# Five norms of a two-block transformer kernel, transposed and drained in halves of 256 tokens

## The chip, the cores and the metric

One Trainium2 chip, of which the kernel uses one core. The metric is the device time of one execution in microseconds (us). Three executions of the kernel before took 1539.36, 1539.92 and 1539.93 us. Engines: PE is TensorE's matrix products, PEld its weight loads, DVE is VectorE, ACT ScalarE, POOL GpSimd, and SP the engine that issues most DMAs.

## The reference

512 tokens of width 1024 go through two blocks, in float32, with 256 context tokens beside the second.

```python
def first_block(x, ...):
    hn = rms_norm(x, norm1_g)
    proj = hn @ w_in                       # 2304 columns: q, k, v of two attentions
    ...                                    # head norms, rope, two attentions
    mixed = concatenate([rms_norm(out_a, outa_norm_g), rms_norm(out_b, outb_norm_g)])
    x = x + mixed @ w_out
    x = x + conv_ffn(rms_norm(x, norm2_g), w_up, conv_w, conv_b, w_down)   # D_FF = 2816, width 3

def second_block(x, c, ctx, ...):
    sh1, sc1, g1, sh2, sc2, g2 = split(silu(c) @ w_ada + b_ada)            # the same for the context
    hx = rms_norm_2(x, norm1) * (1 + sc1) + sh1
    hc = rms_norm_2(ctx, norm1) * (1 + csc1) + csh1
    zx, xbc_x, dt_x, qx, kx, vx = split_projection(hx @ w_in)              # likewise hc @ w_in
    ...                                    # SSD scan in both directions, windowed attention
    x = x + g1 * (concatenate([ssd_x, attn_x]) @ w_out)
    h2 = rms_norm_2(x, norm2) * (1 + sc2) + sh2
    x = x + g2 * hier_moe(h2, ...)         # 32 experts, the best two per token, width 512
    return rms_norm_2(x, norm_final)
```

## The kernel before, in words

Every engine has one queue of instructions, written out by hand; an engine runs its queue in order and waits on counters ("steps") that another engine ticks. The eight banks of PSUM are handed out in a fixed round, in the order of `banks.plan`; a user of a bank waits until the bank's last reader is done. Weights come in units of 128 by 2048 numbers into slots of a ring; SP issues the load of a unit when the products on the slot's last unit are done (`grown`).

**Products.** A float32 product is made of three products of rounded parts: high by high, high by low, low by high. For weights ScalarE copies the high part (`high_part`, L1046) and VectorE subtracts it to get the low part (`low_part`, L1904). `grow` (L1405 records each product) takes the rows of a weight unit by unit and adds to up to eight banks, one for each side (tile of 128 tokens, 512 columns) of the output.

**Norms.** `norm(name)` stands once on each of three engines. ScalarE sums the squares of each tile of 128 tokens (L1094) and takes the root (L1038); VectorE takes the reciprocal (L1930) and scales the tile into `xn` (L1932); TensorE transposes the 4 tiles in 32 blocks of 128 by 128 (`tr`, L1408) into eight banks, bank j holding row block j of 1024 for all 512 tokens; ScalarE drains each bank to `hT_high` (L1116), with gain and shift, and VectorE the rest to `hT_low` (L1950, for norm1_2 L1947 and L1948). Then the products follow, each waiting for its row (`hT_row`). The norms meant here are mix1 (ahead of w_out), norm2 (ahead of w_up), context and norm1_2 (ahead of the second w_in, whose first columns k, v, dt are called w_kvd, the next z and q w_zq), mix2 (ahead of the second w_out) and norm2_2 (ahead of the experts). Products of the identity whose result nobody reads (`unread`, the fillers) stand in TensorE's queue ahead of the first transpose and of the last one:

```python
            UNREAD = {"mix1": (12, 5), "norm2": (4, 4), "context": (6, 3), "norm1_2": (4, 12), "mix2": (9, 7),
                      "norm2_2": (11, 7)}
```

**First stage.** w_in is multiplied in five column groups c, each in two halves of the rows (two units). A projection (c, tile t) is copied and squared by ScalarE (L1141, L1142), its head norms and rope are done on VectorE (L1987 to L2023), and its heads are transposed by TensorE (`heads_transposed`), which stands in TensorE's queue one or two tiles' products behind. ScalarE makes the high part of the next group's first unit ahead of tile 0 of a group.

**FFN.** 22 units f of w_up give 256 columns each (a gate and a value half gv); ScalarE and VectorE do the convolution (L1228, L2118, L2120), gelu and product, one unit behind. Behind the last unit `hidden_high(0)`, `hidden_low(0)`, the modulation's gains (`mod_gain`) and the context norm follow, then w_down.

**w_kvd.** Six outputs of 272 columns, four of tokens and two of context, copied on VectorE (L2151) behind the low part of w_zq's first unit. TensorE's next step are the modulation's gate rows (`ada_rows(6)`, ADA_GATES), which take the banks of these outputs.

**End.** The 32 experts run in pairs; results are spread to the tokens by products of four tiles, added by VectorE (L2448); ScalarE sums squares for the final norm (L1397), VectorE scales each tile by root and gain (L2498), and SP stores the four tiles.

Of the kernel before, what the change touches and what calls it, by code (L numbers as in the profile page):

```python
# [9 lines left out]
ALU = mybir.AluOpType  # L10
# [115 lines left out]
class Banks:  # L126
# [3 lines left out]
    def __init__(self, banks, sems):  # L130
        self.banks, self.sems, self.order, self.at = banks, sems, [], {}
        self.opened = 0

    def plan(self, key, freed):
        self.at[key] = len(self.order)
        self.order.append((key, freed))

    def open(self, pe, key):
        n = self.at[key]
        assert n == self.opened, (key, n, self.opened)  # L140
        self.opened += 1
        if n >= 8:
            steps, step = self.order[n - 8][1]
            steps.wait(pe, step)
        return self.banks[n % 8]

    def close(self, ins, key):
        ins.then_inc(self.sems[self.at[key] % 8], 1)

    def filled(self, eng, key):  # L150
        n = self.at[key]
        eng.wait_ge(self.sems[n % 8], n // 8 + 1)
        return self.banks[n % 8]
# [3 lines left out]
def two_blocks(nc, consts_d, rope1_d, dist_d, h_d, inp, out):  # L157
    ctx = ExitStack()
    with ctx:
# [77 lines left out]
        hid_high = hT_high[:, 0:4, :].rearrange("p (b f) n -> p b f n", b=2)  # L237
        hid_low = hT_high[:, 4:8, :].rearrange("p (b f) n -> p b f n", b=2)
# [86 lines left out]
        dist_in = [sem(f"dist_in{h}") for h in range(H)]  # L325
# [32 lines left out]
        hT_act = steps("hT_by_act", [k for s in NORMS for k in halves(s) if k[1] % 2 == 0 or s in SPLIT_NORMS])  # L358
        hT_dve = steps("hT_by_dve", [k for s in NORMS for k in halves(s) if k[1] % 2 == 1 or s in SPLIT_NORMS])

        def hT_step(k):
            return hT_act if k[1] % 2 == 0 and k[0] not in SPLIT_NORMS else hT_dve
# [66 lines left out]
        GROWN = {"w_out": (KT // 2, ("out1", TT - 1, 1)), "w_down": (ND, ("down", TT - 1, 1)), "w_kvd": (2, ("kvd", AT - 1)),  # L429
# [27 lines left out]
        kvd_copied = steps("kv_dt_copied", range(AT))  # L457
# [74 lines left out]

        plan_norm("norm1")
        for c in range(5):
            for n in range(4 * c, 4 * c + 4):
                banks.plan(("proj", n), (pj_ready, n) if n < 16 else (v_tail, n - 16))
                if n % 2 and n >= 4:
                    banks.plan(("qkT", 4 * c - 2 + n % 4 // 2), (qk_drained, 4 * c - 2 + n % 4 // 2))
            if c < 4:
                for n in range(4 * c, 4 * c + 2):  # L540
                    banks.plan(("qkT", n), (qk_drained, n))
# [12 lines left out]
        plan_norm("mix1")  # L554
        for k in SIDES:
            banks.plan(("out1",) + k, (x1, k))
        plan_norm("norm2")
        for f in range(FT):
            for g in range(2):
# [3 lines left out]
        plan_norm("context")  # L563
        for k in SIDES:
            banks.plan(("down",) + k, (x2, k))
        plan_norm("norm1_2")
        for t in range(AT):
            banks.plan(("kvd", t), (kvd_copied, t))
# [40 lines left out]
        plan_norm("mix2")  # L609
        for k in SIDES:  # L610
            banks.plan(("out2",) + k, (x3, k))
# [114 lines left out]
        final_y = steps("final_y", range(TT))  # L726
# [9 lines left out]
        LAST_PIECES = [(E // 2 - 1, t) for t in range(TT)]  # L736
# [125 lines left out]
        def _(sp):  # L862
            for key, place, width, parts, _ in UNITS:
# [26 lines left out]
                if key == ("w_up", 2):  # L890
                    banks.filled(sp, ("hT", "norm2", KT - 1))
# [43 lines left out]
            for t in range(TT):  # L935
                final_y.wait(sp, t)
                sp.dma_start(out[0, t * P:(t + 1) * P, :], normed_out[:, t, :]).then_inc(stored, 16)
            sp.wait_ge(stored, 16 * TT)
# [3 lines left out]
        def _(pool):  # L942
# [3 lines left out]
            for h in range(H):  # L946
                pool.dma_start(dists[h], dist_d[h]).then_inc(dist_in[h], 16)
# [72 lines left out]
            with pool.If(later_n > 0):  # L1020
                with pool.Fori(0, later_n) as i:
                    pool.wait_ge(piece_added, held(pool, TT * i + ALL_PIECES))
                    g.tensor_copy(late[:, 0:1], C("slot")[:, bass.ds(i + E, 1)])
                    g.tensor_copy(late[:, 1:2], place_weight[:, bass.ds(i + E, 1)]).then_inc(late_ready, 1)
                    gather(i + E, i + E, 0, i + E)
            g.memset(warm[:, 6:7], 0)
# [3 lines left out]
        def _(act):  # L1030
# [41 lines left out]
            def hidden_high(i):  # L1072

                hidden.wait(act, 2 * i + 1)
                if i >= 2:
                    products(act, ("w_down", i - 2))
                else:
                    banks.filled(act, ("up", FT - 1, 1))
                hid_high_ready.tick(s.activation(hid_high[:, i % 2, :, :], hid[:, 2 * i:2 * i + 2, :], ACT.Copy), i)
# [19 lines left out]

            def norm_drains(name):  # L1100
                gain = NORMS[name][-1]
                for k in halves(name):
                    if k[1] % 2 == 0 or name in SPLIT_NORMS:
                        j = k[1]
                        bank = banks.filled(act, ("hT",) + k)
                        dst = hTc[:, j, :] if name == "context" else (hT_high if name in SPLIT_NORMS else hT)[:, j, :]
                        if name == "norm1_2" and j % 2 == 1:

                            if j >= 3:
                                hT_dve.wait(act, (name, j - 2))  # L1110
                            sc, sh = gain(j)
                            act_chain.link(act, s.activation(conv_g[:, 1, :], bank[:, :], ACT.Identity, scale=sc, bias=sh))
                            hT_act.tick(s.activation(dst, conv_g[:, 1, :], ACT.Copy), k)
                            continue
                        sc, sh = gain(j)
                        hT_act.tick(s.activation(dst, bank[:, 0:dst.shape[1]], ACT.Identity, scale=sc, bias=sh), k)  # L1116
# [8 lines left out]
            for n in range(18):  # L1125
                if n < 16:
                    c, t = PROJ[n]
                    if t == 0:
# [13 lines left out]
                    pj_ready.tick(s.activation(sq[:, n % 2, :], bank[:, :], ACT.Square, scale=by_row), n)  # L1142
                    head_summed.wait(act, n)
# [18 lines left out]
                if n < 16 and n % TT == TT - 1:  # L1162
                    high_part("w_in", 2 * (n // TT) + 3)
# [48 lines left out]
            norm_drains("mix1")  # L1212
# [3 lines left out]
            norm("norm2", lambda t: x1.wait(act, (t, 1)), lambda: high_part("w_up", 0))  # L1216

            for f in range(FT + 1):
                if f < FT:
                    high_part(*SPLITS[SPLIT_AT["w_up", f] + 1])  # L1220
                    if f == FT // 2:
                        norm_tiles("context", lambda t: act.wait_ge(ctx_in, 16))
                    for gv in range(2):
# [13 lines left out]
            hidden_high(0)  # L1237
            mod_done.wait(act, "first")
            norm_drains("context")
# [7 lines left out]
            norm("norm1_2", lambda t: x2.wait(act, (t, 1)), lambda: high_part("w_kvd", 1))  # L1247
# [98 lines left out]
            norm_drains("mix2")  # L1346
            for i in range(1, KT // 2):
# [42 lines left out]
            with act.If(later_n > 0):  # L1390
                with act.Fori(0, later_n) as i:
                    expert(i + E, 0, i + E)
                    result_high(i + E, 0, TT * i + ALL_PIECES)
            s.activation(warm[:, 5:6], eps, ACT.Sqrt)
            for t in range(TT):
# [3 lines left out]
                rooted.tick(root(roots[:, t:t + 1], sums[:, t:t + 1], D), ("final", t))  # L1399

        @block.tensor
        def _(pe):
# [11 lines left out]
            UNREAD = {"mix1": (12, 5), "norm2": (4, 4), "context": (6, 3), "norm1_2": (4, 12), "mix2": (9, 7),  # L1415
# [1112 lines left out]
```

## Time and profile before

| | |
|---|---|
| median of 3 runs | 1539.92 us (1539.36 to 1539.93) |
| profiled execution, its own time | 1540.29 us |
| its span, first to last instruction | 1538.5 us |
| mean granted clock of TensorE | 0.985 |
| PE busy | 95% of the span |
| DVE, ACT, POOL busy | 58%, 34%, 6% |
| HBM traffic over the span | 205 GB/s |

The page gives the busy time of each engine, the chain of work that ended last and the costliest groups; the trace behind it has each instruction with its start, its duration and, in brackets, the idle time of its engine just before it and what ended that.
### The profile page before, as it was taken

Reading aid. Unit: us, or ns where it says so; the run is one execution under the profiler, and the core shown is the slowest. Engines: PE = TensorE matmul, PEld = TensorE weight load, DVE = VectorE, ACT = ScalarE, POOL = GpSimd, SP = SyncE. Lnnn points to the kernel's source line nnn. Section 1 sums busy time; section 2 is a strip of 40 time slices with the busy share of each in tenths; the row PEclk is TensorE's granted clock in tenths of the full one; section 3 lists DMA queues with packets and bytes.
Section 4 is the critical chain, followed back from the end, with each engine's and each line's share of the span. In section 5 each row is a group of like instructions: output and inputs, shape, how many; then the busy total and the mean of one; then the engine's idle time right before and its main releaser. Section 6 shows DMA issues by size and latency. Waiting matters only on the chain.

```text
span 1538.5 us, 20723 instructions
## 1 busy us (share of the span) xinstructions
PE 1464.0 (95%) x7998; PEld 1011.3 (66%) x7998; DVE 888.9 (58%) x1573; ACT 529.4 (34%) x949; POOL 99.5 (6%) x133
## 2 busy tenths in 40 slices
PE   7999999999999999999999898989999999999996
PEld 6887668888888878887887677874434434444333
DVE  4756884558787667764575685553444444444435
ACT  5455773443443332242334785211111101111102
POOL 0001000000000000001003331001010001000100
PEclk9999999999999999999999999999999999999998
DMA  8123011254544257704022102468999999999994
GB/s 264 55 83 124 2 56 28 70 176 140 148 128 127 89 175 269 255 15 137 28 82 70 41 30 113 179 269 351 392 405 413 405 411 402 407 398 403 401 417 167
DMA packets 113595, 312.59 MB, mean 203 GB/s; under 512 B 14127, under 2 KB 65743, under 8 KB 91995
## 3 DMA queue, kind: packets, MB, share of 16 engines
q1 hardware_dynamic: 109987, 303.30, 53.2%
q0 software_dynamic: 3200, 7.87, 1.6%
q8 instruction: 65, 1.06, 0.3%
q14 instruction: 31, 0.25, 0.0%
q10 hardware_dynamic: 312, 0.10, 0.0%
HBM read 311.18 MB, written 4.25 MB: 205 GB/s over the span
## 4 chain that ended last, share of the span: by engine, by line
PE 83%; DVE 6%; DMA 4%; ACT 3%; issue 2%; SPq 2%; POOL 0%; DVEq 0%; POOLq 0%; ACTq 0%
PE bank L1405 75%; PE bank L1408 7%; DMA arena<-in_w_up 3%; SPq L887 1%; DVE hTc L2428 1%; ACT arena L1334 0%; SPq L884 0%; DVE hT L2439 0%; DVE ring L2254 0%; DVE x_res L2317 0%; DVE xn L2316 0%; DVE arena L2498 0%; ACT hT_high L1116 0%; ACT early_up L1319 0%; ACT weights_high L1046 0%
## 5 line engine op out<-in xcount | busy, mean ns | idle before, releaser
L1405 PE MATMUL bank<-weights_high,hT_high 128*128 128x512 f32 (+2 forms) x736 | 256.0, 386 | 7.1 <-DVE hT_low L1950 2.9
L1405 PE MATMUL bank<-weights_low,hT_high 128*128 128x512 f32 (+2 forms) x560 | 213.3, 381 | 0.0
L1904 DVE TENSOR_TENSOR weights_low<-ring,weights_high 128x2048 fp32r<-128x2048 f32 (+2 forms) x59 | 131.1, 2222 | 131.0 <-ACT weights_high L1046 130.1
L1046 ACT ACTIVATE weights_high<-ring 128x2048 fp32r<-128x2048 f32 (+2 forms) x59 | 109.6, 1858 | 189.3 <-PE bank L1405 154.5
L1405 PE MATMUL bank<-hT_high,weights_high 128*128 128x512 f32 x416 | 163.8, 394 | 0.8 <-DVE hT_low L1950 0.8
L1405 PEld LDWEIGHTS bank<-weights_high,hT_high 128*128 128x128 f32 x736 | 139.9, 190 | 34.1 <-issue 8.2
L1405 PE MATMUL bank<-hT_high,weights_low 128*128 128x512 f32 x416 | 161.9, 389 | 0.0
L1405 PE MATMUL bank<-hT_low,weights_high 128*128 128x512 f32 x416 | 161.9, 389 | 0.0
L2428 DVE TENSOR_TENSOR hTc<-bank,mod_gain 128x512 f32<-128x512 f32 x32 | 22.1, 691 | 187.2 <-PE bank L1408 187.2
L1405 PE MATMUL bank<-ring,hTc 128*64 128x512 f32 (+1 forms) x544 | 121.0, 583 | 0.0
L1405 PEld LDWEIGHTS bank<-weights_low,hT_high 128*128 128x128 f32 x560 | 106.8, 191 | 19.4 <-issue 0.2
L1405 PE MATMUL bank<-arena,hTc 128*64 128x512 f32 x480 | 106.0, 593 | 2.5 <-DMA arena<-in_w_up 2.5
L1372 ACT ACTIVATE hTc<-bank 128x512 f32<-128x512 f32 x32 | 19.1, 597 | 216.2 <-PE bank L1405 216.2
L1405 PEld LDWEIGHTS bank<-hT_high,weights_high 128*128 128x128 f32 x416 | 78.1, 188 | 20.2 <-issue 3.4
L1405 PEld LDWEIGHTS bank<-hT_high,weights_low 128*128 128x128 f32 x416 | 78.1, 188 | 16.4
L1405 PEld LDWEIGHTS bank<-hT_low,weights_high 128*128 128x128 f32 x416 | 78.1, 188 | 16.0
L1405 PEld LDWEIGHTS bank<-ring,hTc 128*64 128x64 f32 (+1 forms) x544 | 41.4, 140 | 71.1 <-issue 69.9
L1405 PE MATMUL bank<-ring,hT 128*64 128x512 f32 x256 | 68.6, 686 | 18.3 <-DVE hT L2439 18.3
L1384 ACT ACTIVATE expert_y_high<-arena 128x512 fp32r<-128x512 f32 x32 | 20.2, 631 | 189.6 <-DVE arena L2462 189.6
L1405 PE MATMUL bank<-weights_high,hT_low 128*128 128x512 f32 (+1 forms) x224 | 85.3, 381 | 0.0
L1228 ACT ACTIVATE arena<-bank,convw 128x512 f32<-128x512 f32 x44 | 34.3, 779 | 145.5 <-PE bank L1405 145.5
L1405 PEld LDWEIGHTS bank<-arena,hTc 128*64 128x64 f32 x480 | 34.6, 137 | 70.8 <-issue 70.5
(343 smaller groups left out, 2410.3 us busy)
## 6 DMA issues: line engine op xcount, KB each, us to landing
arena<-in_w_down SPq DMA_DIRECT2D x16, 2048.0 KB, 15.7
ring<-in_w_gate SPq DMA_DIRECT2D x32, 1024.0 KB, 12.3
ring<-in_w_up SPq DMA_DIRECT2D x32, 1024.0 KB, 15.6
ring<-in_w_down SPq DMA_DIRECT2D x16, 2048.0 KB
arena<-in_w_gate SPq DMA_DIRECT2D x30, 1024.0 KB, 14.3
arena<-in_w_up SPq DMA_DIRECT2D x30, 1024.0 KB, 16.4
xn<-in_w_ada SPq DMA_DIRECT2D x48, 512.0 KB, 4.7
ring<-in_w_up SPq DMA_DIRECT2D x44, 512.0 KB, 5.1
```

Of the source, the lines that this page charges most:

```text
L887: sp.dma_start(dst, src).then_inc(more_in, 16)
L1046: high_ready.tick(s.activation(part_view(w_high, key), raw_view(key), ACT.Copy), k)
L1228: tap_mid.tick(s.activation((conv_g, conv_v)[gv][:, f % 2, :], bank[:, :], ACT.Identity, scale=convw[:, 44 + ch:45 + ch], bias=convw[:, 13 ...
L1372: s.activation(gu[:, par, :], ps[1][:, :], ACT.Copy).then_inc(gu_ready, 1)
L1384: s.activation(y_high[:, place, :], y_scaled, ACT.Copy).then_inc(y_high_ready, 1)
L1405: return nc.tensor.matmul(o, lhsT, rhs, start=start, stop=stop)
L1408: return nc.tensor.transpose(o, i, ident[0:n, 0:n])
L1904: low_ready.tick(v.tensor_tensor(part_view(w_low, key), raw_view(key), part_view(w_high, key), ALU.subtract), k)
L2428: v.tensor_tensor(xT[:, par, :, :], ps[0][:, :].rearrange("p (j n) -> p j n", j=KT), wide(mod_gain[:, 2, :], BLK), ALU.mult).then_inc(xt_s ...
```

## The change: norms in halves, and what moves with them

Mix1, norm2, norm1_2 and mix2 (IN_HALVES) are transposed and drained in two halves of 256 tokens. A half takes four banks, each with two row blocks j of 256 tokens. The first half of norm2 and of norm1_2 is transposed between outputs 5, 6 and 7 of the last pass of the products ahead; the second half of all four stands among the products behind. w_out and the second w_out take their first two units for tokens 0 to 255, then (after the transposes) for tokens 256 to 511, then go on as before; units 0 and 1 of w_up are done for the first half and then for the second; w_kvd starts with the context's outputs. Their fillers go, but for 10 of mix1 and 6 of mix2. The context norm, with two row blocks in a bank, stands ahead of the last unit of w_up, and hidden part 0 is made at unit 12. In the first stage a table (HEADS_AFTER) puts the transposes of heads later, the high part of unit 2 goes behind the copy and square of projection 0, and a second table (HIGH_AFTER) places the odd units' parts. At the end the last expert pair's products of the first of the two experts go ahead of the second's result, GpSimd and ScalarE do tile 0's final norm, and the last tile is scaled and stored in two halves. VectorE's adds alternate with the scalings of norm2 and norm1_2.

```diff
+        SPLIT = 256
+        IN_HALVES = SPLIT_NORMS[1:]
+        HEADS_AFTER = {(1, 0, 0): 0, (1, 0, 2): 1, (1, 1, 1): 2, (1, 1, 3): 3, (2, 0, 1): 4, (2, 0, 3): 5, (2, 1, 0): 6,
+                       (2, 1, 2): 7, (2, 1, 3): 8, (3, 0, 0): 9, (3, 0, 1): 10, (3, 0, 3): 11, (3, 1, 2): 12, (3, 1, 3): 13,
+                       (4, 0, 1): 14, (4, 0, 3): 15}
+        HIGH_AFTER = {1: 3, 5: 5, 10: 7, 15: 9}
...
-        GROWN = {..., "w_kvd": (2, ("kvd", AT - 1)),
+        GROWN = {..., "w_kvd": (2, ("kvd", TT - 1)),
...
+        KVD_ORDER = [*XC, *XT]
...
+            def half_drained(name, half, rows=range(KT)):
+                cols = slice(half * SPLIT, half * SPLIT + SPLIT)
+                for j in rows:
...
+                    hT_act.tick(s.activation(dst, src, ACT.Identity, scale=sc, bias=sh), (name, half, j))
...
-                    if t == 0:
+                    if t == 0 and c:
                         high_part("w_in", 2 * c + 2)
...
+                    if n == 0:
+                        high_part("w_in", 2)
...
+                    if f == FT // 2 + 1:
+                        hidden_high(0)
+                    if f == FT - 1:
+                        mod_done.wait(act, "first")
+                        norm_drains("context")
...
-            UNREAD = {"mix1": (12, 5), "norm2": (4, 4), "context": (6, 3), "norm1_2": (4, 12), "mix2": (9, 7),
-                      "norm2_2": (11, 7)}
+            UNREAD = {"norm2_2": (11, 7)}
...
+            def half_transposed(name, half, fill=0):
+                opened = half_opened(name, half)
+                unread(opened[0], fill)
+                for t in (2 * half, 2 * half + 1):
+                    tile_transposed(name, t, opened)
...
+            def by_halves(name):
+                a, b, ready = range(4), range(4, 8), [half_ready(name, half) for half in range(2)]
+                return [(0, a, ready[:1]), (1, a, ready[:1]), (0, b, ready[1:]), (1, b, ready[1:]), (2, range(8), ready),
+                        (3, range(8), ready)]
+
+            def first_half_after(name):
+                opened = []
+                def first():
+                    opened.extend(half_opened(name, 0))
+                    tile_transposed(name, 0, opened)
+                return {5: first, 6: lambda: tile_transposed(name, 1, opened)}
...
-            norm("mix1")
-            grow("w_out", sides("out1"), two_rows, fresh="mix1")
-            norm("norm2")
+            half_transposed("mix1", 0, 10)
+            grow("w_out", sides("out1"), two_rows, order=by_halves("mix1"), between={1: lambda: half_transposed("mix1", 1)},
+                 then=first_half_after("norm2"))
...
+            up_products(0, first, opened0, False)
+            half_transposed("norm2", 1)
+            opened1 = up_opened(1)
+            up_products(1, first, opened1, False)
+            up_products(0, second, opened0, True)
+            up_products(1, second, opened1, True)
...
+                 order=[(0, range(0, 2), ctx_rows), (0, range(2, 4), a), (1, range(0, 2), ctx_rows), (1, range(2, 4), a),
+                        (0, range(4, 6), b), (1, range(4, 6), b)], between={2: lambda: half_transposed("norm1_2", 1)})
...
-            norm("mix2")
-            grow("w_out2", sides("out2"), two_rows, fresh="mix2")
+            half_transposed("mix2", 0, 6)
+            grow("w_out2", sides("out2"), two_rows, order=by_halves("mix2"), between={1: lambda: half_transposed("mix2", 1)})
...
+            def added_and_scaled(added, out_key, name):
+                for t, n in SIDES:
...
+                    added.tick(v.tensor_tensor(side, bank[:, :], side, ALU.add), (t, n))
+                    if t and n:
+                        norm_tiles(name, [t - 1])
+                norm_tiles(name, [TT - 1])
...
+            final_gained.tick(g.tensor_tensor(normed_out[:, 0, :], x[:, 0, :], final_gain, ALU.mult), 0)
```

## Rows read from the trace of the kernel before

**Rows 1.** The page: busy time of the engines; chain that ended last.

```profile
PE 1464.0 (95%) x7998; PEld 1011.3 (66%) x7998; DVE 888.9 (58%) x1573; ACT 529.4 (34%) x949; POOL 99.5 (6%) x133
...
PE 83%; DVE 6%; DMA 4%; ACT 3%; issue 2%; SPq 2%; POOL 0%; DVEq 0%; POOLq 0%; ACTq 0%
```

**Rows 2.** TensorE's waits by releaser: total us, count, mean us.

```profile
PE bank L1405 <- DVE hT L2439: 19.6, 17, 1.2
```

**Rows 3.** Windows: us, busy of PE, PEld, DVE, ACT, POOL; clock, DMA share, GB/s.

```profile
38.00:42.10 4.10, 4.10 (x12) 3.43 (x13) 3.60 (x8) 1.45 (x3) 0.00 (x0) 0.50 0.00 0
...
291.20:298.60 7.40, 5.81 (x49) 5.44 (x49) 7.00 (x12) 5.64 (x8) 0.00 (x0) 1.00 0.00 0
...
542.90:549.50 6.60, 4.19 (x35) 3.83 (x34) 5.04 (x10) 3.56 (x6) 0.00 (x0) 1.00 0.70 265
...
680.40:683.80 3.40, 3.40 (x17) 3.40 (x16) 3.15 (x5) 2.75 (x5) 0.00 (x0) 0.50 0.02 5
...
946.60:950.00 3.40, 3.40 (x9) 2.64 (x9) 3.40 (x7) 3.01 (x3) 0.00 (x0) 0.50 0.65 270
1117.63:1128.15 10.52, 10.52 (x49) 3.43 (x49) 2.54 (x4) 0.63 (x1) 0.45 (x1) 1.00 1.03 413
1147.43:1159.65 12.22, 12.22 (x49) 3.84 (x49) 2.54 (x4) 0.63 (x1) 0.45 (x1) 0.86 1.03 412
```

**Rows 4.** TensorE's timeline: start, us, line, operation; prices of products and transposes.

```profile
119.02 0.28 PE L1405 MATMUL bank<-weights_low,hT_high 128*128 128x256 f32 x1
...
120.94 0.28 PE L1405 MATMUL bank<-weights_high,hT_low_a 128*128 128x256 f32 x1
...
286.05 0.39 PE L1405 MATMUL bank<-weights_low,hT_high 128*128 128x512 f32 x1
...
291.03 0.39 PE L1405 MATMUL bank<-weights_high,hT_low 128*128 128x512 f32 x1
...
293.15 3.69 PE L1408 MATMUL bank<-const,xn 128*128 128x128 f32 x31 [0.84 <-DVE xn L1932]
```

**Rows 5.** Timelines of ScalarE, VectorE and TensorE in the first stage.

```profile
28.80 1.92 ACT L1046 ACTIVATE weights_high<-ring 128x2048 fp32r<-128x2048 f32 x1 [4.12 <-DMA route_w<-in_w_expert]
...
33.03 0.68 DVE L1987 TENSOR_REDUCE head_sum<-arena 128x8 f32<-128x512 f32 x1
...
38.00 1.09 PE L1408 MATMUL bank<-const,arena 128*128 128x128 f32 x4 [4.96 <-DVE arena L2023]
```

**Rows 6.** TensorE's timeline: first product behind mix1, norm1_2, the gates, mix2.

```profile
247.62 0.47 PE L1405 MATMUL bank<-weights_high,hT_high 128*128 128x512 f32 x1 [0.70 <-DVE hT_low L1950]
...
679.86 0.36 PE L1405 MATMUL bank<-weights_high,hT_high 128*128 128x272 f32 x1 [2.19 <-DVE hT_low L1948]
...
705.10 0.80 PE L1405 MATMUL bank<-weights_high,hT_high 128*128 128x512 f32 x1
...
946.35 0.55 PE L1405 MATMUL bank<-weights_high,hT_high 128*128 128x512 f32 x1 [2.20 <-DVE hT_low L1950]
```

**Rows 7.** VectorE's timeline: low rows of mix2.

```profile
944.69 5.35 DVE L1950 SCALAR_TENSOR_TENSOR hT_low<-bank,gains,hT_high 128x512 fp32r<-128x512 f32 x8
```

**Rows 8.** SP's issue of w_zq; VectorE's low part and copies behind it.

```profile
691.42 19.80 SPq L881 DMA_DIRECT2D ring<-in_w_in  x8
...
698.30 2.29 DVE L1904 TENSOR_TENSOR weights_low<-ring,weights_high 128x2048 fp32r<-128x2048 f32 x1 [14.10 <-ACT weights_high L1046]
700.51 2.17 DVE L2151 COPY arena<-bank 128x272 f32<-128x272 f32 x6
```

**Rows 9.** VectorE's timeline at the end of the kernel.

```profile
1524.75 5.07 DVE L2448 TENSOR_TENSOR x_res<-bank,x_res 128x512 f32<-128x512 f32 x8 [1.30 <-PE bank L1405]
...
1534.10 1.28 DVE L2498 SCALAR_TENSOR_TENSOR arena<-x_res,rstd,xn 128x1024 f32<-128x1024 f32 x1
```

**Rows 10.** GpSimd's and VectorE's timelines about 921 us.

```profile
920.89 1.27 POOL L998 TENSOR_TENSOR xn<-xn,arena 128x512 f32<-128x512 f32 x1
...
921.56 0.62 DVE L2261 TENSOR_TENSOR nmin<-win_min 128x1 f32<-128x1 f32 x1
```

More of the change, by code:

```diff
@@ L890, in _ @@
                 if key == ("w_up", 2):
-                    banks.filled(sp, ("hT", "norm2", KT - 1))
+                    banks.filled(sp, ("hT", "norm2", 1, KT // 2 - 1))
                 if key[0] == "w_up":
@@ L1596, in _ @@
                         if f == gv == 0:
[L1597 to L1600 removed]
+                            hT_dve.wait(pe, ("norm2", tokens.start // SPLIT, j))
+                        for n, (a, b) in enumerate(pairs(wh[:, j, cs], wl[:, j, cs], hT_high[:, j, tokens], hT_low[:, j, tokens])):
+                            last = mm(opened[gv][:, tokens], a, b, j == n == 0, j == KT - 1 and n == 2)
@@ L1613, in context @@
+            grow("w_down", sides("down", hidden_parts), two_rows, lambda i: hid_low_ready.wait(pe, i),
+                 then=first_half_after("norm1_2"))
             def context(t):
                 return lambda i, j: (hTc[:, j, t * P:(t + 1) * P],)
-            grow("w_kvd", [(("kvd", t), (0, 272), token_parts(t) if t < TT else context(t - TT)) for t in range(AT)],
-                 lambda i: range(4 * i, 4 * i + 4), fresh="norm1_2")
+            ctx_rows, a, b = [lambda j: hT_row("context", j)], [half_ready("norm1_2", 0)], [half_ready("norm1_2", 1)]
@@ L1862, in pair_piece, with last_part @@
                 piece(n, t, [2 * pair % 4, 2 * pair % 4 + 1], 2 * pair + 2, n - 1 if n >= 2 else None)
+            def last_part(t, place, part, added=None):
+                if added is not None:
+                    pe.wait_ge(piece_added, added)
+                for half in range(2):
+                    rows = slice(half * BLK, half * BLK + BLK)
+                    last = mm(ps[LAST_BANKS[t] + half][:, :], spread[rows, place, t * P:(t + 1) * P],
+                              (y_high, y_low)[part][rows, place, :], place == 2 and part == 0, place == 3 and part == 1)
+                return last
             unread(ps[0], 13)
@@ L2142, in _ @@
             low_part("w_kvd", 0)
-            for t, n in SIDES:
-                bank = banks.filled(dve, ("down", t, n))
-                side = x[:, t, n * 512:(n + 1) * 512]
-                x2.tick(v.tensor_tensor(side, bank[:, :], side, ALU.add), (t, n))
-            norm("norm1_2", lambda: low_part("w_kvd", 1))
+            added_and_scaled(x2, "down", "norm1_2")
+            half_drained("norm1_2", 0)
+            low_part("w_kvd", 1)
+            half_drained("norm1_2", 1)
             low_part("w_zq", 0)
-            for t in range(AT):
+            for t in KVD_ORDER:
                 bank = banks.filled(dve, ("kvd", t))
```

451 lines of the change are left out of this document (286 added, 165 removed).

## Prediction, made before the change was run

> **What bounds the kernel now.** I read the page first: its busy line and the chain of work that ended last [rows 1]. TensorE is busy 95% of the span and carries 83% of the chain, so an edit is worth what it takes out of TensorE's own order: waits, filler products, transposes, and stretches at the low clock. Then TensorE's waits by releaser: the largest group, 19.6 us in 17 waits of 1.2, lies among the experts and is not touched [rows 2]. Then windows around the norms, read for the granted clock [rows 3]. After the wait of the first stage the clock stands at 0.50 (1.2 GHz) for 4 us; through norm2 and the context norm, whose waits are mostly covered by filler products, it stays at 1.00 (2.4 GHz); after norm1_2 and mix2, which have fillers too but end in an empty wait of 2.2 us [rows 6], it stands at 0.50 for 3.4 us each, which loses 1.7 each. Last I read the engines' timelines for the price of one product and for the first product behind each norm. 512 columns take (291.03−286.05)/22 = 0.226 us, 256 columns (120.94−119.02)/16 = 0.120, a transpose at most 3.69/31 = 0.119, so 16 take about 1.85 [rows 4].
>
> **The sum** is made against the profiled execution, 1540.29 us (span 1538.5 and 1.79 around it). That is 0.37 above the median 1539.92, and the result is brought down by 0.37. Clock times are those of the trace before. Less than 0.2% (3.1 us) can't be told from no change in this kernel. Plus is gain.
>
> **First stage, +5.7 (5.0 to 6.4).** ScalarE starts a high part at 28.80, and copies and squares projection 0 only behind it; VectorE's head sum follows its own low part at 33.03; TensorE, whose next step is the transposes of heads 0, waits to 38.00 (4.96 us) [rows 5] and then works at 0.50 for 4.1 us, which loses 2.0 [rows 3]. The two sets of 12 products around these transposes and the transposes themselves are 5.9 us of work, so all of it ends near 33.0 + 5.0 + 2.0 + 5.9 = 45.9. After the change copy and square (0.6 each) stand ahead of the high part: that runs from about 29.95 to 31.85, the low part to 34.2, and the head chain, 4.97 us in the trace (33.03 to 38.00), ends near 39.0, since the head sum stays behind the low part on VectorE. By the new table TensorE does both sets of products first, from 33.0 to 38.4, waits 0.6, and is through at 39.5. That is 6.3, less 0.5 for a stall where a later projection waits for a copied predecessor. The other heads come one or two sets (2.7 to 5.4 us) later than before and the odd parts of w_in are not needed sooner, so none is late; a second stall like the first, or none, makes the bounds.
>
> **mix1, +0.6 (0 to 1.2).** Before, the first product starts at 247.62 [rows 6]. After: fillers to 242.0, 16 transposes to 243.8, two high rows, two low rows. Rows of 256 columns are not in the trace: VectorE's low row of 512 takes 5.35/8 = 0.67 [rows 7], so half of one costs between 0.33 and 0.67; I take 0.41, nearest to the copy of 272 columns, 2.17/6 = 0.36 [rows 8]. Products start at 245.2: +2.4. The 16 transposes of the second half now stand among the products: −1.85. Their rows are hidden behind four outputs' products; the wait of 1.4 left ahead of the first product has no filler, and is as short as those of rows 2.
>
> **norm2, −3.1 (−3.8 to −1.0).** Before, the window from the last product of w_out to the first of w_up is 7.2 us [rows 3], and units 0 and 1 are 96 products of 512, 21.7 us: 28.9. After: transposes of tiles 0 and 1 among the last outputs, 1.85; then, with no filler, the last add, the scaling of tile 2, root and scaling of tile 3, and the first low row: 3.8; 16 more transposes, 1.85; and 192 products of 256, 23.0. That is 30.5, −1.6. The empty wait of 3.8 is longer than those that left 0.50 behind them [rows 3, 6], so I add a low stretch, −1.5. The Trainium skill, "TensorE: Matmul & The Clock Gate", section "Back-to-back issue gap", gives an isolated gap of N/2.4 + 2.5 ns; by that the split would cost 192 × 0.109 − 96 × 0.216 = 0.2 us, an estimate, and the whole sum would be 1.1 better. The rows differ from it and I go by them.
>
> **Context norm, +4.6 (3.6 to 5.0).** Before, it takes TensorE 6.6 us [rows 3], because VectorE makes the gains of the modulation only behind the last conv work. After, the norm stands ahead of unit 21, whose 48 products of 0.226, 10.9 us, cover the drains; only its 16 transposes stay, 1.85, which makes 4.75; 0.15 goes for the first product of w_down. What is hidden now is unit 21's own work on ScalarE and VectorE, by the first products of w_down, whose first hidden part is already made at unit 12. If the second hidden part were late there, it would cost 1 us: the low bound.
>
> **norm1_2, −2.1 (−4.0 to +0.6).** Before, products start at 679.86, and w_zq's at 705.10 [rows 6]. After, two tile transposes come ahead of w_down's last output, which ends near 671.2; the context's products of w_kvd, which need no token, fill to 674.7; an empty wait follows to 677.6, when low rows 0 to 3 are there; then come the halves, with 16 transposes between. But a weight's slot comes free later: the first part of w_kvd is finished only with tokens 2 and 3, by my count at 692.0, 1.0 later than before. Behind it stand SP's issue of w_zq (before at 691.42), ScalarE's high part, and VectorE's low part (before 698.30 to 700.59) [rows 8], which ends at 701.6. The copies of kvd are queued behind that low part on VectorE, as before (700.51), and the gate products on TensorE need the banks that they read: TensorE waits from 696.8 to 702.05, 5.2 us with no filler. w_zq's first product comes at 704.5, +0.6; a low stretch behind the first wait (1.6) and a part of one behind the second (1.1) make −2.1.
>
> **mix2, −1.1 (−2.5 to +0.6).** VectorE's low part of w_out2 still precedes its low rows, which start at 944.69 [rows 7]; two of them, and products start at 945.6 instead of 946.35 [rows 6]: +0.75. The inner transposes cost 1.85. The low stretch behind [rows 3] stays, since six fillers leave a wait of 5 us.
>
> **Tail, +1.4 (0.5 to 2.0).** Before, eight adds take 5.07 us from 1524.75 and the last of four scalings runs from 1534.10 to 1535.38 [rows 9]. After, place 2 is summed ahead of the last expert's result, so tile 0 is filled 0.65 earlier; GpSimd and ScalarE take one tile off VectorE's queue (1.28 and a reciprocal), but ScalarE's squares of tiles 2 and 3 come behind its extra scaling, so that the last scaling ends at 1534.0 and not earlier. GpSimd's multiply of 1024 columns is two of its rows of 512, 2 × 1.27. A VectorE row of 128x1 took 0.62 beside such a row, for 512 elements' worth of GpSimd reading [rows 10]; if two of the instructions beside it were held as long, about 0.9 of the gain goes: the low bound. The Trainium skill, "SBUF — State Buffer", section "Who interferes with whom", has it that a VectorE instruction with two SBUF inputs waits for a GpSimd instruction that reads SBUF; the adds read a bank and one SBUF operand, so by it they would not wait, and the term would stay at 1.4.
>
> **Experts, 0 (−4 to +3).** No instruction changes there, but some of the 15 pairs' turns show the low clock, 12.22 us where others take 10.52 [rows 3], 1.7 each; by the chain's rows 6 of the 15. Which turns have it can change with the instant at which they begin. Loads are released by TensorE's own steps, so the stage moves as a whole.
>
> Sum: 5.7 + 0.6 − 3.1 + 4.6 − 2.1 − 1.1 + 1.4 = +6.0. 1540.29 − 6.0 − 0.37 = 1533.9.
>
> **Rivals.** (1) The forecast, 1530.5 to 1537: 0.55. (2) Empty waits leave the clock high, as covered ones do [rows 3]: norm2 is −1.6, norm1_2 +0.6, mix2 +0.6, in all 11.9: 1528.0. Against it: 0.50 behind 2.2 us of emptiness, twice. 0.15. (3) The first stage only moves its wait, to a later head or to a bank of the new order: its 5.7 are gone, 1539.6. For it: the head chain on VectorE takes 4.97 us, a set of products only 2.7. Against: the new table spreads the transposes over as many sets as there are. 0.10. (4) Each empty wait costs two low stretches, 1.7 more at four places: 1540.7. For it: the first stage's is 4.1 us long behind a wait of 4.96. 0.10. (5) Slower: all the experts' turns take the low clock, nine more of 1.7, 1549.2; it decides from four more on, where the 6.0 are used up. For it: the waits ahead of those turns [rows 2] are alike, and six do have it. Against: nine don't, in the same order of work. 0.05. (6) The experts' loads and not TensorE set the end, at a time that an earlier start doesn't move: 1539.5. Against: TensorE's waits there are for VectorE [rows 2]. 0.05.
>
> **How the numbers follow.** The range leaves out (5), and about half of (2), (3) and (4) at its two ends: 1527.8 to 1540.4. Faster by over 0.2% (below 1536.8): (2) and nearly all of (1), 0.68; within: (3), most of (4), (6) and the edge of (1), 0.26; slower: (5) and the edge of (4), 0.06.
>
> **What the profile after would show.** TensorE's timeline without a long wait between 33 and 38, and the clock at 1.00 there; the first product of w_down straight behind unit 21, with no filler; an empty wait of some 4 us ahead of w_up and of some 5 ahead of the gates, each with 0.50 behind it; 256-column products 0.12 apart; the last scaling some 1.4 us nearer to the last expert's result. The forecast is wrong if these waits leave the clock high, if the heads' transposes wait elsewhere in the first 100 us, or if the experts' stage, from the first turn to the last add, takes over 3 us more or less than before.

## The result, and the profile after

The changed kernel takes 1537.6 us in the median of 19 runs (1534.65 to 1540.41); the kernel before, run beside it, 1541.03 (1539.27 to 1544.32). The ratio is 0.9977, 95% interval 0.9970 to 0.9983: 3.5 us faster (2.6 to 4.6), where 6.0 were forecast. The profiled execution takes 1537.78 us, its span is 1535.9.

The page of the kernel after, part 1 and the chain by engine of part 4:

```profile
span 1535.9 us, 20822 instructions
...
PE 1459.5 (95%) x7980; PEld 1006.9 (66%) x7980; DVE 893.4 (58%) x1609; ACT 538.4 (35%) x986; POOL 104.0 (7%) x134
...
PE 83%; DVE 6%; DMA 5%; ACT 3%; issue 2%; SPq 1%; POOL 0%; DVEq 0%; ACTq 0%; POOLq 0%
```

Shares as before [rows 1]. What has changed is which waits TensorE has (kernel after, by releaser; total, count, longest):

```profile
PE bank L1494 <- DVE hT L2649: 19.6, 17, 1.2
PE bank L1494 <- DVE hT_low L2131: 10.5, 3, 5.1
...
PE bank L1494 <- DVE arena L2357: 5.1, 1, 5.1
...
PE bank L1494 <- DVE hT_low L2129: 2.3, 1, 2.3
```

The 4.96 us of the first stage [rows 5] are gone; in their place stand three waits for half rows (mix1 1.6, norm2 3.8, mix2 5.1), one ahead of w_kvd's token products (2.3) and one ahead of the gates (5.1). TensorE's timeline of the kernel after, at the places of [rows 4 to 6] (start, duration, line, operation, and in brackets the idle time ahead and its releaser):

```profile
38.80 0.63 PE L1497 MATMUL bank<-const,arena 128*128 128x128 f32 x4 [0.52 <-DVE arena L2226]
...
238.70 0.47 PE L1494 MATMUL bank<-weights_high,hT_high 128*128 128x512 f32 x1 [1.63 <-DVE hT_low L2131]
...
290.17 0.55 PE L1494 MATMUL bank<-hT_high,weights_high 128*128 128x256 f32 x1 [3.76 <-DVE hT_low L2131]
...
313.04 0.28 PE L1494 MATMUL bank<-hT_low,weights_high 128*128 128x256 f32 x1
...
314.96 0.28 PE L1494 MATMUL bank<-hT_high,weights_low 128*128 128x256 f32 x1
...
540.82 0.39 PE L1494 MATMUL bank<-weights_high,hid_ends_high 128*128 128x512 f32 x1
...
668.66 0.36 PE L1494 MATMUL bank<-weights_high,hT_high 128*128 128x272 f32 x1 [2.31 <-DVE hT_low L2129]
...
699.65 0.79 PE L1494 MATMUL bank<-weights_high,hT_high 128*128 128x512 f32 x1
...
941.20 0.77 PE L1494 MATMUL bank<-weights_high,hT_high 128*128 128x512 f32 x1 [5.11 <-DVE hT_low L2131]
...
1515.30 5.35 PE L1494 MATMUL bank<-ring,hT 128*64 128x512 f32 x16 [0.93 <-DVE hT L2649]
```

Set against the same products of before, these give the stage lengths. The ledger, in us, plus is gain; the forecast's terms are divided at the same places (a half's inner transposes stand where they run):

| from, to | before | after | gain | forecast |
|---|---|---|---|---|
| first product of w_in, first of w_out | 233.9 | 225.2 | +8.7 | +8.1 |
| to the end of w_out | 43.6 | 47.5 | −3.9 | −3.7 |
| to up unit 2 | 29.2 | 30.3 | −1.1 | −1.25 |
| to the first of w_down | 229.1 | 224.3 | +4.8 | +4.6 |
| to the first of w_zq | 155.6 | 158.8 | −3.3 | −2.1 |
| to the first of the second w_out | 241.3 | 241.6 | −0.3 | +0.75 |
| to the routing's first product | 55.9 | 58.2 | −2.3 | −1.85 |
| to the first expert's first down product | 42.4 | 44.1 | −1.6 | 0 |
| to the last expert's last down product | 476.0 | 476.6 | −0.6 | 0 |
| to the end of the last scaling | 14.7 | 13.0 | +1.7 | +1.4 |

Up to w_down the forecast holds within 0.6 us a line. Behind it four lines in a row are worse than forecast, by 1.2, 1.05, 0.45 and 1.6, and the experts' by 0.6. Windows of the kernel after at these places (stretch; its length, busy of PE, PEld, DVE, ACT, POOL; clock, DMA share, GB/s), to be read beside [rows 3]:

```profile
33.00:38.40 5.40, 5.28 (x24) 4.04 (x22) 4.89 (x9) 1.46 (x3) 0.00 (x0) 1.00 0.60 192
...
290.20:293.60 3.40, 3.40 (x16) 3.40 (x17) 3.40 (x8) 2.07 (x2) 0.00 (x0) 0.52 0.00 0
...
669.10:672.50 3.40, 3.40 (x17) 3.40 (x17) 3.10 (x6) 1.49 (x3) 0.00 (x0) 0.52 0.00 0
690.02:695.15 5.13, 0.01 (x2) 0.01 (x1) 2.70 (x3) 3.58 (x2) 0.00 (x0) 0.77 0.48 184
695.15:699.80 4.65, 4.65 (x7) 2.07 (x7) 3.56 (x8) 2.01 (x3) 3.52 (x10) 0.52 0.69 227
856.90:863.70 6.80, 5.71 (x26) 3.70 (x27) 4.36 (x14) 6.77 (x21) 0.00 (x0) 0.52 0.00 0
936.08:941.20 5.12, 0.01 (x2) 0.04 (x1) 3.97 (x6) 5.12 (x9) 0.00 (x0) 0.74 0.06 8
941.20:945.60 4.40, 4.40 (x11) 3.49 (x12) 4.38 (x7) 2.06 (x2) 0.00 (x0) 0.52 0.64 229
1030.90:1034.30 3.40, 3.40 (x13) 2.10 (x14) 0.65 (x1) 0.00 (x0) 1.21 (x1) 0.52 0.14 37
1515.30:1520.65 5.35, 5.35 (x18) 1.51 (x18) 1.24 (x2) 0.00 (x0) 0.00 (x0) 0.68 0.01 3
```

The reader is to see the clock column. It is 1.00 where the first stage's wait was, then about 0.5 behind four of the five empty waits of the new order (mix1's 1.6 us left none), and for the two longest, those of 5.1 us, the stretch begins inside the wait. It is also low in three places whose work the change does not touch: 856.9, where before had 3.4 us of it, 1030.9, where before had none, and the last expert's down products at 1515.3, which took 3.65 us before and take 5.35 here.

### The profile page after: what moved, and what is told of

It is laid out like the page before. It is cut to its first block, busy times and chain, and to the rows that moved or that the text cites. A ratio compares the mean times of both kernels' runs of the same rounds, so it can differ in the third digit from the quotient of the medians.

```text
span 1535.9 us, 20822 instructions
## 1 busy us (share of the span) xinstructions
PE 1459.5 (95%) x7980; PEld 1006.9 (66%) x7980; DVE 893.4 (58%) x1609; ACT 538.4 (35%) x986; POOL 104.0 (7%) x134
## 4 chain that ended last, share of the span: by engine, by line
PE 83%; DVE 6%; DMA 5%; ACT 3%; issue 2%; SPq 1%; POOL 0%; DVEq 0%; ACTq 0%; POOLq 0%
PE bank L1494 75%; PE bank L1497 8%; DMA arena<-in_w_up 3%; SPq L936 1%; DVE hTc L2638 1%; ACT arena L1417 0%; DVE weights_low L2085 0%; DVE hT L2649 0%; ACT weights_high L1099 0%; DVE ring L2460 0%; DVE x_res L2527 0%; DMA gains<-in_norm_g 0%; ACT hT_high L1170 0%; DVE xn L2526 0%; DMA ring<-in_w_in 0%
## 5 line engine op out<-in xcount | busy, mean ns | idle before, releaser
L1494 PE MATMUL bank<-weights_high,hT_high 128*128 128x512 f32 (+2 forms) x672 | 236.1, 386 | 10.1 <-DVE hT_low L2131 6.7
L1494 PE MATMUL bank<-weights_low,hT_high 128*128 128x512 f32 (+2 forms) x528 | 200.3, 379 | 0.0
L1494 PE MATMUL bank<-hT_high,weights_high 128*128 128x512 f32 (+1 forms) x448 | 170.4, 380 | 3.8 <-DVE hT_low L2131 3.8
L1494 PE MATMUL bank<-hT_low,weights_high 128*128 128x512 f32 (+1 forms) x448 | 168.2, 376 | 0.0
L1494 PE MATMUL bank<-hT_high,weights_low 128*128 128x512 f32 (+1 forms) x448 | 168.2, 375 | 0.0
L1494 PEld LDWEIGHTS bank<-weights_high,hT_high 128*128 128x128 f32 x672 | 127.6, 190 | 34.7 <-issue 11.5
L1494 PEld LDWEIGHTS bank<-weights_low,hT_high 128*128 128x128 f32 x528 | 100.6, 191 | 18.0 <-issue 0.2
L1494 PEld LDWEIGHTS bank<-hT_high,weights_high 128*128 128x128 f32 x448 | 85.1, 190 | 22.3 <-issue 7.5
L1494 PEld LDWEIGHTS bank<-hT_high,weights_low 128*128 128x128 f32 x448 | 85.0, 190 | 15.1
L1494 PEld LDWEIGHTS bank<-hT_low,weights_high 128*128 128x128 f32 x448 | 85.1, 190 | 14.7
## 6 DMA issues: line engine op xcount, KB each, us to landing
arena<-in_w_gate SPq DMA_DIRECT2D x30, 1024.0 KB, 14.3
```

What stands on the lines that cost most here:

```text
L1494: return nc.tensor.matmul(o, lhsT, rhs, start=start, stop=stop)
```

## The experiments

Two theories went in. One: the halves cost more than they give, by two things, the low clock behind their empty waits and the order of VectorE's queue behind w_kvd. The other: whatever the early stages give, later ones take back (loads, a weight's slot, the clock by chance). Every kernel was timed in five rounds against the kernel before; "over after" is its ratio's gain less the changed kernel's 3.5 us. Ratios have intervals of some ±0.0015, 2.3 us, so differences between two kernels under 3 us are weak. "By landmarks" means by the distances between the same products in the two profiles, one execution each. A whole norm is one taken 512 tokens at a time, as before.

| kernel | median us | ratio to before (95%) | over after, us |
|---|---|---|---|
| after | 1537.6 | 0.9977 (0.9970 to 0.9983) | |
| e1, all four norms whole | 1527.73 | 0.9914 (0.9900 to 0.9928) | 9.7 |
| e2, fillers too long | 1535.63 | 0.9966 (0.9952 to 0.9980) | 1.7 |
| e3, copies first | 1532.46 | 0.9944 (0.9930 to 0.9957) | 5.1 |
| e4, norm2 whole | 1534.56 | 0.9956 (0.9943 to 0.9970) | 3.2 |
| e5, fillers | 1530.80 | 0.9932 (0.9918 to 0.9946) | 6.9 |
| e6, fillers and copies first | 1525.26 | 0.9893 (0.9878 to 0.9909) | 12.9 |
| e7, a choice of halves | 1522.57 | 0.9883 (0.9868 to 0.9898) | 14.5 |
| e8, norm1_2 whole | 1533.47 | 0.9951 (0.9937 to 0.9964) | 4.0 |
| e9, mix2 whole | 1533.92 | 0.9955 (0.9939 to 0.9971) | 3.4 |
| e10, fillers in the experts' turns | 1534.92 | 0.9959 (0.9944 to 0.9973) | 2.8 |
| e11, e7 with e10's fillers | 1523.07 | 0.9884 (0.9866 to 0.9902) | 14.3 |

**e1, the halves undone.**

```diff
-        IN_HALVES = SPLIT_NORMS[1:]
+        IN_HALVES = ()
...
-            UNREAD = {"norm2_2": (11, 7)}
+            UNREAD = {"mix1": (12, 5), "norm2": (4, 4), "norm1_2": (4, 12), "mix2": (9, 7), "norm2_2": (11, 7)}
```

> The changed kernel with its four norms (mix1, norm2, norm1_2, mix2) put back to 512 tokens at a time, fillers included; first stage, context norm and tail stay as changed. Theory A (the halves cost more than they give: by the landmarks of the two traces mix1 +0.4, norm2 -3.3, norm1_2 -3.3, mix2 -1.7, together -7.9 us; first stage +6.5, context +4.9 and tail +1.1 stand by themselves): 11 to 13 us faster than before, about 1529. Theory B (the three other edits are what the later stages give back, whatever the norms do, because loads or the low clock take it): within 2 us of the changed kernel, 2 to 5 us faster than before.

Measured: 13.2 us faster than before (11.1 to 15.4). The first stage, the context norm and the tail stand by themselves; by landmarks they are 5.7 (to the first product of w_out, mix1 whole), 4.8 and 1.7. The halves as a whole cost 9.7 us, where the forecast's four terms (+0.6, −3.1, −2.1, −1.1) say 5.7. Theory B falls.

**e2 and e5, fillers in the empty waits.**

```diff
+                    if fill and n_group in fill:
+                        ...
+                        unread(opened[outs[0]], fill[n_group])
...
             opened0 = up_opened(0)
+            unread(opened0[0], 13)
...
-            grow("w_out2", ..., order=by_halves("mix2"), between=...)
+            grow("w_out2", ..., order=by_halves("mix2"), fill={0: 19}, between=...)
```

(w_out has 5, w_kvd's first token group 7; e2 has 8, 27, 15 and 38.)

> The changed kernel with filler products in its four empty waits: 8 ahead of w_out's first product, 27 ahead of w_up's, 15 ahead of w_kvd's first token product, 38 ahead of the second w_out's (0.117 us each, all shorter together than the wait they stand in). Theory A (what the norms lose beyond their work is the low clock behind empty waits: 1.6, 1.7 and 2.2 us behind norm2, norm1_2 and mix2): clock 1.00 behind these three, first products where they were, 3 to 5.5 us faster than the changed kernel, 6 to 9 faster than before. Theory B (the clock falls anyway, or a filler delays the first product): no gain, within 1 us of the changed kernel.

This run is a miss of its own: one filler is two instructions of 0.117 us, so 27 of them took 6.3 us in a wait of 3.8, and w_up began 1.5 us later than in the changed kernel, measured from the first product of w_in. It gained 1.7 us and tells little.

> As the kernel with fillers before, with half as many: a filler is two instructions of 0.117 us, so the earlier counts made the fillers longer than the waits (6.3 us in a wait of 3.8 ahead of w_up). Now 5, 13, 7 and 19 fillers: 1.2, 3.1, 1.6 and 4.5 us in waits of 1.6, 3.8, 2.3 and 5.1. Theory A (the empty waits' low clock is a real part of the loss): first products where the changed kernel has them, no low clock behind norm2, norm1_2 and mix2; up unit 2 comes 1.0 to 1.6 us earlier relative to the changed kernel, the end of w_kvd 1.5, the end of the second w_out 2; 3 to 5 us faster than the changed kernel. Theory B (low products are hidden, since VectorE's rows pace them): the clock is high and the three landmarks stay within 0.5 us; under 2 us faster than the changed kernel.

Measured: 6.9 us over after, more than theory A's 3 to 5. Windows of e5 behind norm2, norm1_2 and mix2, and ahead of the experts:

```profile
290.25:293.65 3.40, 3.40 (x27) 3.40 (x28) 3.40 (x8) 2.10 (x2) 0.00 (x0) 1.00 0.00 0
667.20:670.60 3.40, 3.26 (x26) 3.29 (x27) 3.31 (x7) 2.19 (x4) 0.00 (x0) 1.00 0.00 0
938.30:942.70 4.40, 4.27 (x19) 3.57 (x20) 4.38 (x7) 2.33 (x3) 0.00 (x0) 1.00 0.69 242
1026.00:1030.00 4.00, 4.00 (x25) 1.99 (x25) 0.79 (x2) 0.00 (x0) 1.21 (x1) 1.00 0.13 32
```

The clock is 1.00 at all four, with VectorE's rows as before, so its rows did not hide the low products. By landmarks, up units 0 and 1 take 25.1 us instead of 26.4, the token products of w_kvd to their end 17.7 instead of 19.2, the second w_out 45.4 instead of 47.4, and the way from the routing to the first expert's down product 42.4 instead of 44.1: 6.4 us in four places where the work is the same and the clock is not.

**e3, the order of VectorE's queue.**

```diff
-            low_part("w_zq", 0)
             for t in KVD_ORDER:
                 bank = banks.filled(dve, ("kvd", t))
                 kvd_copied.tick(v.tensor_copy(kvd[:, t, :], bank[:, 0:272]), t)
+            low_part("w_zq", 0)
```

> The changed kernel with one edit: VectorE copies the six outputs of w_kvd ahead of the low part of w_zq's first unit, not behind it. Theory A (the 5.1 us wait ahead of the gate products is the order of VectorE's queue): the wait is gone, the gates are done when the low part ends, the first product of w_zq comes 3 to 5 us earlier; with the 6.8 us low stretch behind that wait gone too, 4 to 6 us faster than the changed kernel. Theory B (the late slot of w_zq's weight sets it): the wait moves behind the gates and w_zq starts at most 1 us earlier; under 1.5 us faster than the changed kernel.

Measured: 5.1 us. VectorE's timeline in the kernel after, then in e3:

```profile
692.45 2.29 DVE L2085 TENSOR_TENSOR weights_low<-ring,weights_high 128x2048 fp32r<-128x2048 f32 x1 [10.88 <-ACT weights_high L1099]
694.66 2.17 DVE L2357 COPY arena<-bank 128x272 f32<-128x272 f32 x6
```

```profile
687.05 0.44 DVE L2356 COPY arena<-bank 128x272 f32<-128x272 f32 x1 [3.53 <-PE bank L1494]
688.56 0.44 DVE L2356 COPY arena<-bank 128x272 f32<-128x272 f32 x1 [1.07 <-PE bank L1494]
692.85 2.29 DVE L2085 TENSOR_TENSOR weights_low<-ring,weights_high 128x2048 fp32r<-128x2048 f32 x1 [3.85 <-ACT weights_high L1099]
```

VectorE was idle for 10.88 us ahead of the low part while finished banks waited behind it. In e3 the gates run as soon as w_kvd is done, TensorE then waits 2.05 us for the low part itself, and from the end of w_kvd to w_zq it takes 6.8 us instead of 11.8. The low part starts at the same place as before the edit (0.4 later, with the run's own start 0.2 later), so the late slot sets only these 2.05.

**e6, both.** It adds e5's and e3's edits.

> The halved fillers and VectorE's copies of w_kvd ahead of the low part of w_zq together. Theory A (the two losses, order of VectorE's queue and low clock, are separate): the gains add: 5 of the copies and 3 to 5 of the fillers, 8 to 10 us faster than the changed kernel, 11 to 13.5 faster than before. Theory B (the low clock costs little): 5 to 6 faster than the changed kernel, as with the copies alone.

Measured: 12.9 over after, against 6.9 + 5.1 = 12.0 if they add: within the noise they do, and theory A's 8 to 10 was too low. With both repaired, the kernel with four halved norms is 3.2 us faster than e1, the one with four whole ones (0.9893 against 0.9914; the intervals overlap).

**e4, e8, e9, one norm whole at a time.** Each undoes the parts of its norm in e1's way (e8 the order of w_kvd's outputs too).

```diff
-        IN_HALVES = SPLIT_NORMS[1:]
+        IN_HALVES = ("mix1", "norm1_2", "mix2")      # e4; e8 ("mix1", "norm2", "mix2"); e9 ("mix1", "norm2", "norm1_2")
```

> The changed kernel with norm2 alone put back to 512 tokens. Theory A (halves of norm2 lose 3.3 us by the landmarks, of which 1.6 is the low clock behind the empty wait of 3.8): 2.5 to 4 us faster than the changed kernel, 5.5 to 8 faster than before, and no low stretch behind w_up's first product. Theory B (the loss is made elsewhere and only shows there): within 1 us of the changed kernel.

> The changed kernel with norm1_2 alone put back to 512 tokens, the order of w_kvd's outputs too. Theory A (its halves lose 3.1 us up to the first product of w_zq, by the late weight and the copies behind its low part, and 1 more to the low clock): 3 to 4.5 us faster than the changed kernel; no wait ahead of the gate products. The prediction's term for it was -2.1. Theory B (the loss between w_down and w_zq is chance of the clock): within 1 us of the changed kernel.

> The changed kernel with mix2 alone put back to 512 tokens, its fillers too. Theory A (the inner transposes, 1.85 us, and the 5 us empty wait with a longer low stretch cost 1.9 net against the 0.5 that the earlier start gives; the low stretch at 1031, ahead of the experts, is another matter): 1.5 to 2.5 us faster than the changed kernel. Theory B (the low stretch at 1031 us hangs on mix2's wait too): 3 to 4.5 us faster, and no low stretch between the second w_out and the first expert's result. The prediction's term was -1.1.

Measured over after: 3.2, 4.0 and 3.4 us; the sum, 10.6, is 0.9 more than e1's 9.7, which also gives up what mix1's halves gain. The forecast's terms were 3.1, 2.1 and 1.1. e9 shows theory B's signs: there is no low stretch between the routing and the first expert, and of the 3.6 us between the two spans 2.3 lie at the second w_out and 1.5 there. But e8, with mix2 halved, has none there either, so that this stretch hangs on mix2's wait is not shown. e4's landmarks give 2.7 at norm2 (from the first product of w_out to up unit 2).

**e7, a choice.** Halves for mix1 and norm1_2 only, e3's order, fillers 5 and 7 in their waits, norm2 and mix2 whole.

> Halves kept for mix1 and norm1_2 alone, norm2 and mix2 whole with their old fillers; copies of w_kvd ahead of the low part; 5 fillers ahead of w_out's and 7 ahead of w_kvd's first token product. Theory A (by landmarks halves are worth +0.6 in mix1, -1.8 in norm2, +1.9 in norm1_2 once the copies come first, -1.7 in mix2): 2 to 4 us faster than the kernel with all four norms whole, 15 to 17 faster than before. Theory B (any half costs its transposes and gives nothing): slower than the kernel with all norms whole by 1 us or more.

Measured: 18.0 us faster than before (15.7 to 20.3), the fastest kernel here beside e11, and 4.8 faster than e1 where 2 to 4 were expected. The moved line alone would not have helped e1: its gates follow w_kvd without a wait. By landmarks e7 is 3.8 shorter than e1 between the first products of w_down and w_zq (151.9 us against 155.7), of which 1.7 is a low stretch behind norm1_2's wait that e1 has and e7 has not; e8, whose whole norm1_2 has none, takes 154.2. Halves can pay, then, where other work covers the wait.

**e10 and e11, the experts.** The page's low clock in the experts' turns is the prediction's fifth rival, and its largest unknown.

```diff
             def down(n, par, kpar, read):
...
+                if isinstance(n, int) and n % 2:
+                    unread(ps[3], 4)
                 pe.wait_ge(hid_ready, n + 1)
```

(The wait for `y_weighted` moves ahead of the fillers.)

> The changed kernel with 4 filler products (0.94 us) in each odd expert's turn, in the empty wait of 1.16 us ahead of its down products; nothing else. Theory A (the low clock of seven turns is that wait's): no low stretch from 1080 to 1500 us, 8 to 12 us faster than the changed kernel. Theory B (loads at some 405 GB/s bound the experts and only hide behind the low clock): the clock is high, but TensorE waits for loads of expert weights instead; 0 to 4 us faster. Theory C (the clock falls there whatever stands in the wait): within 1 us.

> The kernel with halves for mix1 and norm1_2 only, copies of w_kvd first, fillers in their waits, and the 4 fillers in each odd expert's turn as well. Theory A: 8 to 12 us faster than the same without the turns' fillers, 26 to 30 faster than before, about 1512. Theory B (loads bound the experts): 0 to 4 us faster than without them.

Measured: 2.8 over after, and e11 the same as e7 (0.9884, 0.9883). TensorE's waits in e10, and the experts' window (1060 to 1500 us) of e10:

```profile
PE bank L1494 <- DMA arena<-in_w_up: 9.8, 7, 1.9
...
PE bank L1494 <- DVE hT L2651: 5.2, 16, 1.2
```

```profile
1060.00:1500.00 440.00, 426.48 (x2304) 193.97 (x2302) 193.42 (x317) 46.76 (x87) 37.30 (x54) 1.00 1.00 402
```

The clock is 1.00 through all turns, and the waits for VectorE have shrunk from 19.6 us to 5.2; but 9.8 us of waits for the experts' weights have come, where the kernel after had 1.3, at the same 401 to 402 GB/s and a DMA share of 1.00. From the first expert's first down product to the last expert's last, e10 takes 474.8 us against 476.6 in the kernel after, e11 475.5 against e7's 474.9. Of the 1.8 between the first two, 1.7 is the low stretch over the last expert's down products at 1515.3, where no loads are left (DMA share 0.01). Up to the first of those products the kernel after takes 471.9 us with six low stretches, and e10 471.8 with none. The loads set this part; the low clock in it costs next to nothing, and only behind it, over the last products, it costs its 1.7.

## Why the prediction was right or wrong

**First stage, +5.7.** Right: 5.7 by landmarks in e1, the wait for heads 0 is 0.52 us (0.6 forecast) at a clock of 1.00.

**mix1, +0.6.** Right in what can be told: the first product comes 3.0 us earlier than in e1, measured from the first product of w_in, and the inner transposes take 1.8 of that back (w_out takes 45.4 us in e4, 43.6 in e1). That leaves 1.2 in the kernel after; e4 has 0.5, as its first product of w_out comes 0.8 later.

**norm2, −3.1.** Right: 3.76 us of empty wait (3.8 forecast), a low stretch of 3.4 us behind it; 3.2 by e4's ratio, 2.7 by its landmarks. VectorE's half rows are 3.22 us for 8, 0.40 each, where I took 0.41. Products of 256 columns lie (314.96−313.04)/16 = 0.120 apart. The Trainium skill's formula ("TensorE: Matmul & The Clock Gate", section "Back-to-back issue gap") gives 0.109, an estimate; the measurement decides.

**Context norm, +4.6.** Right: +4.8, w_down's first product directly behind unit 21.

**norm1_2, −2.1.** The waits came as forecast (2.31 ahead of the token products; late weight, copies behind the low part, and 5.13 us ahead of the gates where 5.2 were forecast), but the stage lost 3.3. The step that failed is "a part of one behind the second (1.1)": the low stretch at the gates is 6.8 us long, and 4.5 of it lie behind the wait, in TensorE's work, which costs 2.2 to 2.3.

**mix2, −1.1.** Too small: −2.3 behind its first product, and ahead of it 1.05 less than forecast. "The low stretch behind stays" failed: it runs 4.2 us into the products instead of 3.4. What is missing ahead of the first product is not mix2's: the stretch at 856.9, in the windows' stage, is 6.8 us long instead of 3.4. e3 and e8, with mix2 halved and 3.4 us of it, take 240.4 and 240.8 us there, 0.4 to 0.9 less than before, where +0.75 was forecast; so the longer stretch goes with about 1.0. It is 6.8 in e1 too, with mix2 whole, and missing in e10, with mix2 halved, so its length does not hang on mix2's halves.

**Experts, 0.** Failed by 2.2. Two low stretches that before did not have cost 1.6 at 1030.9, ahead of the first turn, and 1.7 at 1515.3, over the last expert's down products; the turns between, with the same six low stretches as before, take 1.1 us less. The stretch at 1030.9 stands in four of the five profiles with an empty wait of 5.1 us ahead of the second w_out (after, e3, e4, e10, not e8) and in none of the others (before, e1, e2, e5, e6, e7, e9, e11), but its own place has work in it and no long wait; why it comes there is open. The one at 1515.3 stands in six of the thirteen profiles (after, e2, e4, e5, e6, e8), with and without mix2's empty wait; that too is open.

**Tail, +1.4.** +1.7. GpSimd's multiply took 2.44 us (2 × 1.27 forecast), and six adds beside and ahead of it 3.68, 0.61 each, not held. That agrees with the Trainium skill, "SBUF — State Buffer", section "Who interferes with whom": an add with one SBUF operand does not wait for GpSimd's reads.

So the terms for work held, the low clock's did not: I gave it 1.5 + 1.6 + 1.1 at norm2 and norm1_2 and let mix2's 1.7 stand, 5.9 in all; e5 gets 6.9 back without touching the gates' wait, whose stretch cost 2.2 to 2.3 more. The forecast also put the low clock at nothing where the change does not reach, and there it cost about 1.0 at 856.9, 1.6 at 1030.9 and 1.7 at 1515.3; why it comes at these places is open. The rivals: (2), clock stays high, is refuted by the windows; (3), the first stage only moves its wait, by the 0.52 us left there; (5), all the experts' turns low, by the same six as before. (4), two stretches for each wait, came nearest: the waits of 5.1 us have 6.8 us each, partly inside the wait, but those of norm2 and norm1_2 have 3.4 and mix1's none. (6) was put at 0.05 as "loads set the end at a time that an earlier start doesn't move"; e10 shows half of that: loads do set the length of the stage, but e7 shows that it moves as a whole when it starts earlier.

## What to carry to other kernels

Whoever splits a stage to start earlier must count the empty waits that the split opens on TensorE: here four of five came with 3.4 to 6.8 us at half clock, and fillers fitted to the wait (counted in instructions, two for each filler) gave 6.9 us back. An engine that idles behind one late operand while finished banks stand behind it is worth a look at its queue's order: one moved line gave 5.1 us. And a low clock in a stage that loads bound cost next to nothing here, so find out what bounds a stage before curing its clock.

## What the runs showed of the hardware that was not expected

The empty wait's length does not fix the low stretch. Behind the wait of 2.3 us ahead of w_kvd's token products there are 3.4 us of it in the kernel after, e3 and e9, and none in e4 and e10, with the same wait. In e10 (TensorE's timeline and the window behind it):

```profile
670.04 0.36 PE L1494 MATMUL bank<-weights_high,hT_high 128*128 128x272 f32 x1 [2.31 <-DVE hT_low L2131]
...
670.04:673.44 3.40, 3.40 (x27) 3.40 (x28) 3.31 (x7) 1.94 (x4) 0.00 (x0) 1.00 0.00 0
```

e8, with norm1_2 whole as before, has none behind that norm's wait of 2.16 us, where before had 3.4 behind 2.19. So between two single profiles 1.7 us at such a place can be chance, which is why the verdicts above go by ratios over several executions first. In the experts' turns, with the same order of work, there were 6 to 9 low stretches in all kernels without fillers there: at the same six turns in before, after and e1, partly at other turns in the rest. A filler of one float32 product of 128 by 128 is two instructions, 0.234 us together.
